# Band outputs split later, a second transpose bank earlier, and the gate scaling on another engine, in a one-layer hybrid attention trunk

## The diff under test

- The split of A's head outputs into hi and lo (b_split "y", 128x1024) moves from 9 steps after V7's end to the start of block PG3. The probabilities of odd B heads, which had used the memory of those outputs (y_f), go to kb instead, whose last reader is the second transpose of B's keys; the load of ln_g, which overwrites kb, waits for the last head's transposes.
- Transposes use two banks in turn from ("kb_turn", 0) on, in the middle of V7, and no longer from ("v_turn", 7, 0). The second bank is bank 2, and the second pv bank is 3 (swapped). The second transpose of B's keys is put two steps later, QB0's one step sooner.
- The scaling of the gate rows by the inverse sum goes from VectorE to ScalarE (an activation with a per-row scale), for A heads one step later in the list. Its factor 0.5 goes into VectorE's last operation of pv.
- For head 8 alone, scale and the second transpose stand one step sooner.

```diff
--- before.py
+++ after.py
@@ -124,7 +124,7 @@
 RING = 4
 PV_BANK, TURN_BANK, SCORE_BANK = 7, 6, 4
 BANK_OF, DONE_AT, PREVIOUS = {}, {}, {}
-LATE_RING, PV_BANK_2, TURN_BANK_2 = 2, 2, 3
+LATE_RING, PV_BANK_2, TURN_BANK_2 = 2, 3, 2
 _count, _last, _ring = 0, {}, 0
 for _b in BLOCKS:
     _n = 2 if kind(_b) in "KV" else 1
@@ -179,7 +179,7 @@
             spare = k1 + 1 if n == 0 else end[b]
             stages += [(end[b], ("v_evac", n)), (spare + 2 - (n == H_A - 1), ("v_turn", n, 0)), (spare + 3 + (0 < n < H_A - 1), ("v_turn", n, 1))]
             first, late = (k1 + 4, 0) if n == 0 else (start[b] + 1, 1)
-            stages += [(first, ("scores", n)), (first + 1, ("least", n)), (first + 2, ("exp", n)), (first + 3, ("norm", n)), (first + 3, ("scale", n)),
+            stages += [(first, ("scores", n)), (first + 1, ("least", n)), (first + 2, ("exp", n)), (first + 3, ("norm", n)), (first + 4, ("scale", n)),
                        (first + 4, ("turn", n, 0)), (first + 5 + late, ("turn", n, 1))]
             at = v1 + 3 if n == 0 else end[b] + 6
             stages += [(at, ("pv", n)), (at + 1, ("pv_sum", n))]
@@ -192,7 +192,7 @@
                 stages += [(end[b] + 1, ("sigmoid", b)), (end[f"PLE{n}"] + 2, ("gate", b))]
             if what[0] == "Q":
 
-                stages.append((start["V7"] + 5 if b == "QB0" else end[b] + (7 if b == "QB1" else 4), ("block_turn", b)))
+                stages.append((start["V7"] + 4 if b == "QB0" else end[b] + (7 if b == "QB1" else 4), ("block_turn", b)))
     heavy = [start[b] + i for b in BLOCKS if kind(b) in "KV" and number(b) >= 2 for i in range(8)]
     heavy = [n for i, n in enumerate(heavy) if i % 4 != 3][:2 * ROUNDS]
     assert len(heavy) == 2 * ROUNDS
@@ -201,13 +201,13 @@
     stages.append((heavy[-1] + 2, ("pick_mask",)))
     e = end["V7"]
     v7 = start["V7"]
-    stages += [(v7 + 3, ("kb_turn", 0)), (v7 + 4, ("kb_turn", 1)), (e + 1, ("b_split", "v")), (e + 9, ("b_split", "y"))]
+    stages += [(v7 + 3, ("kb_turn", 0)), (v7 + 6, ("kb_turn", 1)), (e + 1, ("b_split", "v")), (start["PG3"], ("b_split", "y"))]
     for i in range(H_B):
         at = e + 3 + B_PERIOD[0] * i // B_PERIOD[1]
 
         sooner = 1 if i == H_B - 1 else 0
-        stages += [(at + n - sooner * (what in ("y_hi", "y_lo")), (what, H_A + i)) for what, n in B_STAGES.items()]
-        stages += [(at + n, ("turn", H_A + i, r)) for r, n in enumerate(B_TURNS)]
+        stages += [(at + n - sooner * (what in ("y_hi", "y_lo")) - (i == 0 and what == "scale"), (what, H_A + i)) for what, n in B_STAGES.items()]
+        stages += [(at + n - (i == 0 and r), ("turn", H_A + i, r)) for r, n in enumerate(B_TURNS)]
     assert at + B_STAGES["pv"] <= end["OA3"]
     for n, stage in sorted(stages, key=lambda s: s[0]):
         put(n, *stage)
@@ -235,7 +235,7 @@
     return TURNS.index(stage)
 
 
-FIRST_LATE_TURN = TURNS.index(("v_turn", H_A - 1, 0))
+FIRST_LATE_TURN = TURNS.index(("kb_turn", 0))
 
 
 def second_bank(n):
@@ -523,7 +523,7 @@
 
     def prob_of(head):
 
-        return y_f if head >= H_A and head % 2 else prob
+        return kb if head >= H_A and head % 2 else prob
 
     def y_parts(k):
         at = slice(B_AT["y"] + k * P, B_AT["y"] + (k + 1) * P)
@@ -646,7 +646,8 @@
                     toep_load(number(b))
                 if b == "OB0" and s == (2, 0):
 
-                    pool.wait_ge(b_lo, len(b_parts))
+                    pool.wait_ge(b_lo, b_parts.index("v") + 1)
+                    pool.wait_ge(turned, turn_no("turn", H_A + H_B - 1, 1) + 1)
                     pool.dma_start(ln_g, io["ln_g"].partition_broadcast(P)).then_inc(ln_in, 16)
                     pool.wait_ge(pick_mask_ok, 1)
                     pool.wait_ge(low_ok, H_A)
@@ -959,13 +960,19 @@
                     if h > H_A + 1:
                         act.wait_ge(turned, turn_no("turn", h - 2, 1) + 1)
                     elif h == H_A + 1:
-                        act.wait_ge(b_lo, b_parts.index("y") + 1)
+                        act.wait_ge(turned, turn_no("kb_turn", 1) + 1)
                     else:
                         act.wait_ge(turned, turn_no("v_turn", max(h - 1, 0), 1) + 1)
                     if h:
                         act.wait_ge(norm_ok, h)
                     nc.scalar.activation(prob_of(h)[:, 0:tiles_of(h) * P], s_ps[:, score_cols(h)], ACT.Exp, bias=low[:], scale=-1.0,
                                          accum_out=total[:]).then_inc(exp_ok, 1)
+                elif what == "scale":
+                    h = step[1]
+                    act.wait_ge(norm_ok, h + 1)
+                    act.wait_ge(gated, GATES.index(g_block(h)) + 1)
+                    at = bass.ts(h % H_A, P)
+                    nc.scalar.activation(gate_rows[:, at], gate_rows[:, at], ACT.Copy, scale=inv[:]).then_inc(scaled, 1)
                 elif what == "turn":
                     _, h, r = step
                     if h:
@@ -1151,19 +1158,12 @@
                     dve.wait_ge(scaled, h)
                 nc.vector.reciprocal(inv[:], total[:]).then_inc(norm_ok, 1)
 
-            def scale(h):
-
-                dve.wait_ge(norm_ok, h + 1)
-                dve.wait_ge(gated, GATES.index(g_block(h)) + 1)
-                at = bass.ts(h % H_A, P)
-                nc.vector.tensor_scalar(gate_rows[:, at], gate_rows[:, at], inv[:], 0.5, ALU.mult, ALU.mult).then_inc(scaled, 1)
-
             def pv(h):
                 pv_ps = pv_of(h)
                 dve.wait_ge(half_ok, h + 1)
                 ch.link(nc.vector.tensor_tensor(pv_sum[:], pv_ps[:, 0:P], pv_sum[:], ALU.add))
                 y = pv_sum[:] if h >= H_A else y_f[:, bass.ts(h, P)]
-                nc.vector.tensor_tensor(y, pv_ps[:, 2 * P:3 * P], pv_sum[:], ALU.mult).then_inc(y_ok, 1)
+                nc.vector.scalar_tensor_tensor(y, pv_ps[:, 2 * P:3 * P], 0.5, pv_sum[:], ALU.mult, ALU.mult).then_inc(y_ok, 1)
 
             done = 0
             for step in SCHEDULE:
@@ -1294,8 +1294,6 @@
                     nc.vector.tensor_tensor(x_lo[:, at], src, f(x_hi[:, at]), ALU.subtract).then_inc(b_lo, 1)
                 elif what == "norm":
                     norm(step[1])
-                elif what == "scale":
-                    scale(step[1])
                 elif what == "pv_sum":
                     pv(step[1])
                 elif what == "y_lo":
```

## The computation

```python
proj = x @ w_in + b_in
qa, ka, va, ga, qb, kb, vb, gb, qi, ki, wi = split(proj)
ya = chunk_relpos_attention(qa, ka, va, rel_bias)          # group A: 8 heads of 128
# per block of 128 queries: the indexer's scores, the top 256 keys, attention over them
score = einsum('bqh,bqhs->bqs', wi, relu(einsum('bqhd,bsd->bqhs', qi, ki)))
yb = indexed_sparse_attention(rope(qb), rope(kb), vb, rope(qi), rope(ki), wi, topk=256)
y = concatenate([ya * silu(ga), yb * silu(gb)], -1) @ w_out
ple = sigmoid(x @ w_pg + b_pg) * (p @ w_ple)
out = layer_norm(ALPHA * x + y + ple, ln_g, ln_b)
```

## The kernel as it stood

| | |
|---|---|
| median of 3 runs | 584.96 us (583.72 to 588.07) |
| profiled execution | 584.28 us, span of its slowest core 582.2 us |
| spans of the 8 cores | 580.2, 575.0, 577.8, 580.3, 575.5, 582.2, 581.5, 575.7 us |
| busy, slowest core | TensorE 559.0 us (96%), VectorE 430.3 (74%), ScalarE 276.6 (48%), GpSimd 109.2 (19%) |
| chain of waits, slowest core | TensorE 87%, VectorE 6%, DMA 3%, issue 2%, ScalarE 1% |

### Profiler output for the unedited kernel

The page is one execution under the profiler, slowest core; times in us unless marked ns, Lnnn a source line. Parts: engine busy times, 40 slices in busy tenths (PEclk is TensorE's granted clock), DMA queues, the critical chain, the costliest instruction groups (busy, mean ns, idle before and its releaser), DMA issues.

```text
span 582.2 us, 8642 instructions; the slowest of 8 cores (575.0 to 582.2 us)
## 1 busy us (share of the span) xinstructions
PE 559.0 (96%) x3340; PEld 513.7 (88%) x3340; DVE 430.3 (74%) x649; ACT 276.6 (48%) x394; POOL 109.2 (19%) x80
## 2 busy tenths in 40 slices
PE   6999999999999999999999999999897999999993
PEld 5999999778999989989989989989886788888882
DVE  3677673995435787686688677776479789999997
ACT  4554422685532262262253262262257577686680
POOL 2000620005323016015016025028004100100000
PEclk9899999999999999999999999999999799999997
DMA  8767783999123147256268267164069998999811
GB/s 224 246 185 228 236 170 107 274 326 274 65 74 100 37 159 245 94 163 225 73 176 247 75 178 244 40 209 144 36 202 321 295 362 265 262 328 343 310 60 72
DMA packets 32584, 111.74 MB, mean 192 GB/s; under 512 B 3888, under 2 KB 6336, under 8 KB 32160
## 3 DMA queue, kind: packets, MB, share of 16 engines
q1 hardware_dynamic: 30240, 102.32, 55.8%
q0 software_dynamic: 2304, 8.88, 5.6%
HBM read 110.13 MB, written 1.05 MB: 191 GB/s over the span
## 4 chain that ended last, share of the span: by engine, by line
PE 87%; DVE 6%; DMA 3%; issue 2%; ACT 1%; SPq 0%; DVEq 0%; ACTq 0%
PE banks L661 78%; PE banks L775 3%; PE banks L856 3%; DMA x_home<-in_w_slabs 1%; DVE slab_lo L1023 1%; DMA raw<-in_x_t 1%; PE banks L857 1%; PE banks L820 1%; PE banks L821 1%; DVE row L1325 0%; DVE row L1315 0%; ACT slab_hi L876 0%; DVE score L1211 0%; DVE gate_rows L543 0%; DVE banks L1145 0%
## 5 line engine op out<-in xcount | busy, mean ns | idle before, releaser
L876 ACT CAST slab_hi<-raw 128x1024 fp32r<-128x1024 f32 (+2 forms) x135 | 127.4, 957 | 77.0 <-PE banks L661 56.7
L1023 DVE TENSOR_TENSOR slab_lo<-raw,slab_hi 128x1024 fp32r<-128x1024 f32 (+2 forms) x107 | 113.3, 1074 | 24.7 <-ACT slab_hi L876 15.7
L661 PE MATMUL banks<-slab_hi,x_hi 128*128 128x512 f32 (+3 forms) x330 | 125.7, 381 | 1.1 <-DVE slab_lo L1023 1.1
L661 PE MATMUL banks<-slab_hi,x_lo 128*128 128x512 f32 (+3 forms) x330 | 122.5, 371 | 0.0
L661 PE MATMUL banks<-slab_lo,x_hi 128*128 128x512 f32 (+3 forms) x330 | 122.1, 370 | 0.0
L661 PE MATMUL banks<-x_hi,slab_hi 128*128 128x384 f32 (+1 forms) x512 | 120.7, 312 | 0.1
L661 PE MATMUL banks<-x_hi,slab_lo 128*128 128x384 f32 (+1 forms) x512 | 119.2, 309 | 0.0
L661 PE MATMUL banks<-x_lo,slab_hi 128*128 128x384 f32 (+1 forms) x512 | 119.2, 309 | 0.0
L625 POOL TENSOR_TENSOR slab_lo<-raw,slab_hi 128x1024 fp32r<-128x1024 f32 x28 | 67.8, 2439 | 249.0 <-ACT slab_hi L876 249.0
L661 PEld LDWEIGHTS banks<-x_hi,slab_hi 128*128 128x128 f32 x512 | 79.9, 188 | 0.9 <-issue 0.4
L661 PEld LDWEIGHTS banks<-x_hi,slab_lo 128*128 128x128 f32 x512 | 79.3, 188 | 0.0
(11 more groups left out here) (198 smaller groups left out, 720.6 us busy)
## 6 DMA issues: line engine op xcount, KB each, us to landing
raw<-in_w_slabs SPq DMA_DIRECT2D x119, 512.0 KB, 5.6
x_home<-in_w_slabs SPq DMA_DIRECT2D x40, 512.0 KB, 8.8
row<-in_w_slabs SPq DMA_DIRECT2D x13, 512.0 KB, 5.6
raw<-in_x_t SPq DMA_DIRECT2D x11, 512.0 KB, 4.7
bias_row<-in_b_rows POOLq DMA_DIRECT2D x13, 256.0 KB, 6.8
row<-in_x_t SPq DMA_DIRECT2D x4, 512.0 KB, 5.5
raw<-in_w_first SPq DMA_DIRECT2D x12, 164.0 KB, 4.3
toeplitz<-in_toep POOLq DMA_DIRECT2D x8, 128.0 KB, 4.9
```

What stands on the lines that cost most here:

```text
L661: last = nc.tensor.matmul(o, ll if p == 2 else lh, rl if p == 1 else rh, start=first and p == 0 and opens, stop=final and p == 2 and closes)
L876: last = nc.scalar.copy(h, raw_of(n)[:, at])
L1023: last = nc.vector.tensor_tensor(l, raw_of(n)[:, at], f(h), ALU.subtract)
```

## Measured

New time over old: 0.9904, so faster.

The changed kernel takes 580.27 us (median of 6 runs, 578.45 to 596.1) against 586.52 us of the kernel before (6 runs); the ratio is 0.9904, 95% interval 0.9874 to 0.9934. On the 584.96 us of before the ratio makes 5.6 us. The forecast was 577.5 us, that is 7.5 us less, and "faster by over 1%" had a chance of 0.74; the measured 0.96% lies just within 1%, which had 0.21, with an interval that reaches to both sides.

The account below looks back on a forecast made before the run. TensorE was taken to bound the kernel, so only its gaps count: 4.3 + 3.5 + 1.5 = 9.3 us at most, about 7.5 after one or two given back to late slab splits. Likeliest 577.5 us, range 574.5 to 581.5.

Parts of the forecast that it names:

- What bounds: TensorE sets the end, 96% busy; work taken from VectorE after 462 us buys nothing directly, only TensorE's gaps count.
- The main cause: Ahead of head 8's pv: TensorE's 4.3 us wait for VectorE's lo part goes, as 3.7 us leave the queue before it.
- The clock: Behind head 8's wait, 440 to 462 us: granted clock, averaging 0.84, stays up without the idle stretch, worth 3.5 us.
- The step that failed: 440 to 462 us: TensorE, no longer held, meets slab splits not ready and gives back one or two microseconds.
- 9.3 us: Most the change could gain: 4.3 at head 8's pv, 3.5 of clock, 1.5 in V7.
- The smaller gap: In V7: a transpose's 1.5 us wait for the only turn bank, which the second bank ends.
- The strongest counter-case: ScalarE's scaling holds up slabs' hi splits, about 1 us per eight B heads: near 592 us; slower by over 1%: 0.05.

## Looking back

### Why the prediction was right in its main line, and where it gave too much

**What bounds.** It was forecast that TensorE's gaps alone count, and that work taken from VectorE elsewhere buys nothing. That is how it came out: in the 98 us from 462 us on, TensorE of core 5 was busy 97.95 us before and 97.99 us after, and from 470 to 560 us it was busy 89.9 to 90.0 of 90 us on all cores of both kernels.

**The main cause.** The kernel became 5.6 us faster (ratio 0.9904), and the largest part of that is that TensorE no longer stands still ahead of the first B head's pv product. It had waited there 1.9 to 4.6 us, by core, for the lo part of that head's second transpose, which stood in VectorE's queue behind the split of A's outputs (1.77 us), the next head's least (1.22 us), a scaling (0.74 us) and slab splits. After the change no core but one waits there (core 2, 0.3 us), and the way from head 7's pv to head 8's shrank from 16.8 to 13.2 us, mean of 8 cores. With the split, the order and the scaling all put back, it took 16.7 us again and the wait was 2.5 to 4.2 us. That kernel's ratio was 0.9960 (0.9938 to 0.9983): by the ratios 3.3 of the 5.6 us are the queue's, by the mean span of all cores 2.4 us. The other 2.3 us did not hang on the queue; 1.0 us of them was gained in block V7, and the rest is not explained. More than one of the three was needed: with the later split but the other two left out the ratio was 0.9952 and the wait still up to 3.2 us, while the split put back alone cost nothing that could be measured.

**The clock.** It was forecast that the granted clock, 0.84 over 440 to 462 us on the slowest core, would stay up without the idle stretch, worth 3.5 us. On that core it did: 1.00 after. Before, the way from head 8's pv to head 9's took 16.0 us on it. Without wait and lower clock it takes 13.2 us (core 3 of the changed kernel) or 12.9 us (two cores with the bias row loaded sooner), which makes the loss 2.9 to 3.1 us there. On the mean core, with 15.0 us, it was about 2 us. The Trainium skill, "TensorE: Matmul & The Clock Gate", section "Part 1: The HAM clock gate", says that the array's clock is gated by recent activity, half rate being the idle state. The trace agrees: in the kernel before the clock fell to 0.50 or near it right behind the wait on all eight cores, and was 1.00 elsewhere from 426 to 480 us.

**The step that failed: what is given back, and to what.** The prediction counted one or two of 9.3 us as given back, to slab splits that would not be ready. No slab was late. What was late was GB1's bias row: GpSimd issues its load only after it has rotated QB1's rows, and on DMA engines that were busy the whole time it took 7.8 to 9.7 us to land, by core. On every core VectorE's evacuation of GB1 began within 0.2 us of that. Before the change TensorE was held for so long at head 8 that the row was there in time on all cores. With that wait gone, VectorE idled up to 2.3 us at GB1's evacuation, head 9's second transpose stood behind it, and TensorE waited 0 to 3.8 us at head 9's pv, 1.9 us on average. On the two slowest cores and one more the clock fell there in its turn. So the two slowest gave back 3.8 us of waiting and about 1.6 us of clock. With the load issued about 7 us sooner the changed kernel took 577.8 us, no core lost its clock there, and the waits fell to 0 to 1.7 us, 1.0 us on average. So about half of the mean wait was the bias row's; what makes the other half was not tested (VectorE was busy 21.10 of 22 us there). The same edit in the kernel before gained nothing (1.0023). That the prediction took one or two microseconds off its sum was right in direction; that the forecast came out near is in part luck, as the reason it gave for them did not occur. The Trainium skill, "DMA: Bandwidth & Descriptors", section "Queues, rings and completion order", states that each DMA engine takes turns between its queues packet by packet. That fits the rows, since a row of 256 KB on GpSimd's queue, apart from the slabs' queue, still took 9.7 us while slabs filled the engines (share 0.98 to 1.00 from 446 to 460 us on core 0); no run here shows the turns themselves.

**The smaller gap.** The 1.5 us wait for the only transpose bank in V7 was counted whole and put down to the second bank. It gave 1.0 us (TensorE busy 23.4 us of the 25 us from 400 to 425 us before, 24.4 us after): in its place stands a wait of 0.6 us for V7's own evacuation. And most of it is not the bank's: in a kernel with one bank there, but with the transposes of B's keys and of QB0 at their new steps, TensorE was already busy 24.1 to 24.2 us and the wait was 0.8 to 0.9 us.

**The strongest counter-case** did not come about. The scaling on ScalarE (0.40 us each) held up no slab that TensorE waited for, and on core 5 ScalarE had no idle time ahead of the eight B heads' scalings. What the scaling by itself is worth was not measured apart.

**The size.** 1.0 us in V7 and 3.6 us ahead of head 8's pv were gained on the mean core; nothing came from head 8 to head 9, and 1.0 us was lost behind it. That makes 3.6 us, and the mean span fell by 3.5 us (578.5 to 575.0 us). Core 5, from whose rows the forecast took all its terms, gained 8.4 us in the profiled executions (582.2 to 573.8 us), but it is no longer the slowest: the slowest core, which is the metric, fell by 3.8 us there and the kernel by 5.6 us over all runs. How far a core is delayed varies between executions, ahead of this stage as well (head 7's pv came at 431.7 to 435.3 us before), so one profiled pair is not the median. The measured 0.96% is at the edge of the "over 1%" that the prediction held likeliest.

### What to carry to other kernels

When a wait on the critical path is taken away, ask what was issued during that wait and was ready only because of it: here a load of 256 KB, put behind other work of its issuing engine, that took 9.7 us on busy DMA engines. Issue such a load as soon as its buffer is free, and not where its consumer stands in program order, if something waits for it: where nothing did, the same edit cost 0.2%. An in-order queue is best relieved ahead of the item that another engine waits for, by order as well as by load; such relievers overlap, so their single effects can't be added up. And look at all cores: the mean core gained its share from the change, the slowest was another one for another reason.

### What was not expected of the hardware

Whether the clock falls behind a wait doesn't follow from the wait's length alone. In the kernel before, a wait of 1.9 us on core 1 was followed by a clock of 0.50 (448 to 450 us), and in the changed kernel one of 1.8 us on core 6 as well (463 to 465 us), while one of 2.5 us on core 7 of the changed kernel was followed by 1.00 in every window of 2 us from 460 to 466 us:

```profile
448.00:450.00 2.00, 2.00 (x11) 2.00 (x11) 2.00 (x3) 0.43 (x1) 0.00 (x0) 0.50 1.01 360
```

```profile
463.00:465.00 2.00, 2.00 (x9) 1.81 (x8) 2.00 (x3) 0.92 (x2) 0.00 (x0) 0.50 1.02 414
```

```profile
460.00:462.00 2.00, 1.38 (x12) 1.38 (x13) 1.68 (x2) 2.00 (x3) 0.00 (x0) 1.00 1.01 346
462.00:464.00 2.00, 2.00 (x13) 1.77 (x13) 2.00 (x4) 1.44 (x3) 0.00 (x0) 1.00 1.01 375
```

Nor does the length set the price: in the kernel before, a wait of 4.5 us on core 6 was followed by 14.5 us to head 9's pv and one of 4.3 us on core 5 by 16.0 us, against 12.9 us without wait and lower clock, so 1.6 and 3.1 us were lost. The price of such a wait thus lies between nothing and 3.1 us, and in both kernels the slowest cores (core 5 before, cores 0 and 2 after) are among those that paid it.
